# Expert activations of a mixture-of-experts layer written in blocks by the parity of their index

## The edit

VectorE's multiply reads its two operands in their own order, as before, but writes the even indices of each 256 columns as one block of 128 and the odd ones as the next. The transposes then read four blocks of 128 neighbouring columns. The count of instructions, their order and their waits are the same.

```diff
-                            tt(hid_e[f % 2], silu_e[f % 2], pass_tile_in(dve, ("u", f), i)[:, :], ALU.mult)\
+
+                            by_parity = [v.rearrange("p (h c k) -> p h c k", h=2, k=2)
+                                         for v in (silu_e[f % 2], pass_tile_in(dve, ("u", f), i)[:, :])]
+                            tt(hid_e[f % 2].rearrange("p (h k c) -> p h c k", h=2, k=2), *by_parity, ALU.mult)\
                                 .then_inc(emptied["d"], 1)
...
                     for n in range(4):
-
-                        rows = hid_e[f % 2][:, 256 * (n // 2):256 * (n // 2) + 256].rearrange("p (c k) -> p k c", k=2)
-                        turn_over(ps[:, P * n:P * n + P], rows[:, n % 2, :], P, filled if n == 3 else None)
+                        turn_over(ps[:, P * n:P * n + P], hid_e[f % 2][:, P * n:P * n + P], P, filled if n == 3 else None)
```

## What the kernel has to compute

```
def swiglu(x, wg, wu, wd):
    return (jax.nn.silu(x @ wg) * (x @ wu)) @ wd

def moe_swiglu(x, w_router, b_router, wg, wu, wd):
    ...
    for e in range(N_EXPERTS):
        out = out + gates[..., e:e + 1] * swiglu(x, wg[e], wu[e], wd[e]).astype(f32)
```

## Where the time went without the edit

| | |
|---|---|
| time, median of 3 runs | 1623.56 us (1622.9 to 1624.56) |
| the profiled execution's own time | 1620.61 us |
| its span in the trace | 1618.9 us |
| granted TensorE clock, mean | 0.985 of full speed |
| busy: PE, PEld | 1560.0 us (96%), 1358.0 us (84%) |
| busy: DVE, ACT, POOL | 1314.0 us (81%), 970.6 us (60%), 123.9 us (8%) |
| DMA, mean over the span | 288 GB/s |

### Its profile

How to read it: one execution, slowest core, us unless ns; L and a number is a source line. 1 busy time by engine, 2 the same in 40 slices (tenths; PEclk the granted TensorE clock), 3 DMA queues, 4 the chain that set the end, 5 groups by cost and what they waited for, 6 DMA issues and landing times.

```text
span 1618.9 us, 25086 instructions
## 1 busy us (share of the span) xinstructions
PE 1560.0 (96%) x9392; PEld 1358.0 (84%) x9392; DVE 1314.0 (81%) x1409; ACT 970.6 (60%) x877; POOL 123.9 (8%) x149
## 2 busy tenths in 40 slices
PE   7999999999999999999999999999999999999993
PEld 6897999999999897888888888888888888888882
DVE  5973767677677477988988989988988998989997
ACT  2123454443453536777777777777777777777772
POOL 3020000100012001010010010010010010011111
PEclk9999999999999999999999999999999999999997
DMA  8552567856465337999999999999999999999991
GB/s 219 141 134 95 174 193 225 274 173 196 120 163 122 108 117 296 384 367 374 395 371 376 377 382 379 391 381 370 373 383 376 388 371 378 378 383 380 406 377 29
DMA packets 153169, 466.15 MB, mean 288 GB/s; under 512 B 24008, under 2 KB 28088, under 8 KB 138750
## 3 DMA queue, kind: packets, MB, share of 16 engines
q1 hardware_dynamic: 142302, 436.23, 74.0%
q0 software_dynamic: 7424, 22.29, 5.0%
q10 hardware_dynamic: 3376, 6.73, 1.1%
HBM read 445.58 MB, written 17.72 MB: 286 GB/s over the span
## 4 chain that ended last, share of the span: by engine, by line
PE 85%; DVE 9%; ACT 3%; issue 2%; DMA 1%; ACTq 0%; DVEq 0%
PE bank L1804 82%; PE bank L1807 3%; DVE piece_lo L1116 3%; DVE ssm L1116 1%; ACT piece_hi L844 1%; DVE scr L1116 1%; ACT ssm L883 0%; DVE r_all L1116 0%; DVE w_lo L1116 0%; DVE wide L1520 0%; DMA wide<-in_x_prompt_dram 0%; DMA piece<-in_w_proj_b_dram 0%; DVE ssm L1762 0%; DVE ssm L1760 0%; DVE r_all L1466 0%
## 5 line engine op out<-in xcount | busy, mean ns | idle before, releaser
L1116 DVE TENSOR_TENSOR w_lo<-weights,w_hi 128x2048 fp32r<-128x2048 f32 x337 | 767.8, 2291 | 94.7 <-ACT w_hi L1048 94.4
L1048 ACT ACTIVATE w_hi<-weights 128x2048 fp32r<-128x2048 f32 x337 | 647.3, 1921 | 222.6 <-PE bank L1804 214.9
L1804 PE MATMUL bank<-w_hi,xg_hi 128*128 128x512 f32 x896 | 352.7, 394 | 2.4 <-DVE xg_lo L1116 1.7
L1804 PE MATMUL bank<-w_hi,xg_lo 128*128 128x512 f32 x896 | 349.8, 390 | 0.0
L1804 PE MATMUL bank<-w_lo,xg_hi 128*128 128x512 f32 x896 | 349.3, 390 | 0.0
L1116 DVE TENSOR_TENSOR piece_lo<-piece,piece_hi 128x1024 fp32r<-128x1024 f32 x126 | 150.7, 1222 | 79.4 <-ACT piece_hi L844 78.4
L844 ACT ACTIVATE piece_hi<-piece 128x1024 fp32r<-128x1024 f32 x126 | 129.8, 1055 | 119.8 <-PE bank L1804 78.4
L1804 PEld LDWEIGHTS bank<-w_hi,xg_hi 128*128 128x128 f32 x896 | 168.7, 188 | 38.4 <-DVE w_lo L1116 2.3
L1804 PEld LDWEIGHTS bank<-w_hi,xg_lo 128*128 128x128 f32 x896 | 168.3, 188 | 35.4
L1804 PEld LDWEIGHTS bank<-w_lo,xg_hi 128*128 128x128 f32 x896 | 168.5, 188 | 33.8
L1804 PE MATMUL bank<-w_hi,hidT_hi 128*128 128x512 f32 x448 | 176.9, 395 | 0.8 <-DVE w_lo L1116 0.8
(11 more groups left out here) (316 smaller groups left out, 1943.3 us busy)
## 6 DMA issues: line engine op xcount, KB each, us to landing
weights<-in_w_moe_gate_dram SPq DMA_DIRECT2D x113, 1024.0 KB, 7.3
weights<-in_w_moe_up_dram SPq DMA_DIRECT2D x112, 1024.0 KB, 7.5
weights<-in_w_moe_down_dram SPq DMA_DIRECT2D x112, 1024.0 KB, 7.3
piece<-in_w_in_dram SPq DMA_DIRECT2D x48, 512.0 KB, 4.5
piece<-in_w_ffn_gate_dram SPq DMA_DIRECT2D x22, 512.0 KB, 4.6
piece<-in_w_ffn_up_dram SPq DMA_DIRECT2D x22, 512.0 KB, 4.5
piece<-in_w_ffn_down_dram SPq DMA_DIRECT2D x22, 512.0 KB, 4.0
out_rows<-x_hi POOLq DMA_DIRECT2D x17, 512.0 KB, 5.5
```

Source lines behind the costliest of these rows:

```text
L1048: act.activation(w_hi[s % PAIRS][:, :], ring_slot[:, :], ACT.Copy).then_inc(w_hi_ready, 1)
L1116: return dve.tensor_tensor(out, a, b, op)
L1804: signals(pe.matmul(out, lhsT, rhs, start=start, stop=stop, skip_group_check=True), signal)
```

## Measured

| | before | after |
|---|---|---|
| median of 5 runs | 1623.74 us (1622.9 to 1625.43) | 1632.21 us (1631.58 to 1634.71) |
| span of the profiled execution | 1618.9 us | 1632.0 us |
| granted TensorE clock, mean | 0.985 | 0.982 |
| busy PE, DVE | 1560.0, 1314.0 us | 1566.8, 1329.5 us |

A forecast was written before the change was run, and what follows sets the result against it. The prediction took TensorE to bound the expert stage. From 1623.6 us it took 2.2 us for the transposes and added 9.6 us of stalls at 24 pairs, giving 1631; it predicted 1630 us, range 1620.5 to 1637.

The forecast's parts named there:

- TensorE bounds the stage, and VectorE has little slack at a slot: Expert stage: TensorE busy 889.09 of 890 us, VectorE 802.36 us, with slack on average but little at each slot.
- The transposes give back 2.2 us: TensorE's 224 hidden transposes: eight take 1.03 us contiguous instead of 1.11 strided; 28 groups x 0.08 = 2.2 us, all on the path.
- Each multiply grows by 0.38 us, a pair by 0.77: VectorE's scattered write: about 0.75 ns an element, so 0.38 us more per 512-column multiply, 0.77 per pair, which took 1.28.
- an operation in another part of the kernel: Line 1340, in-order read, scattered write: 618 ns for 256 elements, where a contiguous operation of 264 takes 428.
- A pair stalls TensorE by 0.4 us, 24 times, 9.6 us: Slot behind a pair: w_lo slack 0.3 to 0.4 us against 0.77 us longer; 24 pairs (8 passes of three) lose 9.6 us.
- the one that the forecast read: Pair whose next w_lo began at 1038.48 and ended near 1040.7; TensorE began that slot at 1041.08.
- the eight single chunks are absorbed: The 8 single chunks, outside the 24 pairs: their longer multiplies should be absorbed, adding nothing to the time.
- The sum: Whole kernel: 1623.6 - 2.2 + 9.6 = 1631 us; slower by over 0.2% given a chance of 0.54.
- The other outcome: VectorE's write turns out free, only the transposes' gain is left: 1621.4 us; within 0.2% given a chance of 0.36.

## Looking back

### Why the prediction was right, though it took all pairs to stall alike

**The main cause.** VectorE's multiply now writes neighbouring elements 512 bytes apart, and that makes it 1.10 instead of 0.68 us, and two in a row 2.05 instead of 1.28 us. Two of them stand in a row ahead of a `w_lo` that, at 22 of the 24 pairs, was done only 0.3 to 0.6 us before TensorE needed it. Now it is late and TensorE stops, which costs about 0.57 us at 15 pairs and 0.24 us at 7. With this write put alone into the kernel before (the transposes read as they did, and so take the wrong columns), the expert stage grew from 955.9 to 967.1 us and the time by a ratio of 1.0081; with the same blocks written in order the multiply was back at 0.68 us and the time at 1620.72 us, ratio 0.9983 (0.997 to 0.9995) to the kernel before.

**TensorE bounds the stage, and VectorE has little slack at a slot.** This reading was right. VectorE idled 88 of the 890 us looked at before, far more than the 56 x 0.42 = 24 us that were added, and the time still rose: with the two multiplies of a pair one slot apart, all that added work stayed and the kernel took 1621.59 us. The average idle time told nothing of this; the 0.3 us ahead of one slot did.

**The transposes give back 2.2 us.** The forecast counted the 224 transposes as 28 groups of eight and took 0.08 us from each. With the contiguous read alone, eight transposes took 1.03 instead of 1.11 us and the expert stage 953.7 instead of 955.9 us, 2.2 less. The measured time of that kernel, ratio 0.9995 (0.9981 to 1.0009), is too wide to confirm or deny so little; the traces carry this point.

**Each multiply grows by 0.38 us, a pair by 0.77.** The forecast read this off an operation in another part of the kernel that writes with 128 bytes between neighbours, 0.75 ns an element. One multiply grew by a little more, 1.10 - 0.68 = 0.42 us for 512 elements, 0.83 ns each; the pair grew by 2.05 - 1.28 = 0.77 us, as forecast, since the rows of the two overlap by more than before. That the write was the cause there and here was a guess at the time. The kernel that keeps the permutation but writes in order shows it for this multiply; of the other operation it was not tested. The Trainium skill, SBUF — State Buffer, in its section "Door 1: The DMA port swizzle", says that SBUF has lines of 16 bytes, that it takes two accesses to the same line for full bandwidth, and that each access which crosses to a new line pays. The slow write, which leaves its line at each element, and the free read of the operand in SBUF, whose step of 8 bytes leaves two elements in each line, both agree with it.

**A pair stalls TensorE by 0.4 us, 24 times, 9.6 us.** The write alone added 11.2 us to the stage, 11.2 / 24 = 0.47 us a pair in the mean, but no pair loses this. At 15 pairs, like the one that the forecast read, TensorE lost 0.56 to 0.61 us: its next product came 0.43 us late, which is the 0.4 of the forecast, and the one behind it 0.34 instead of 0.23 us later, which the forecast had no term for. At the third pair of the first seven passes the `w_lo` had been done 0.6 instead of 0.3 us early, and only 0.23 to 0.27 us were lost. In the last pass the second pair lost 0.70 us and the third next to nothing. That 24 x 0.4 came near the measured sum is partly luck: the forecast took one pair for all, and the smaller loss at the third pairs made up for most of what was missing at the others. That the eight single chunks are absorbed was right: at none of them did TensorE fall behind the kernel before.

**The sum.** 1623.6 - 2.2 + 9.6 gave 1631, and 1630 was forecast; 1632.21 us came out, inside the range of 1620.5 to 1637. With the measured sizes it is 11.2 - 2.2 = 9.0 us, against 8.5 us in the medians and 9.5 us in the stage, of which 0.9 us arose ahead of the first multiply. The other outcome that the forecast allowed for, a write that costs nothing and 1621.4 us, is what the kernel with the ordered write came to, at 1620.72 us.

### What to carry to other kernels

When a layout has to be permuted on the way, let the elementwise operation take its steps on the read side and write from front to back: here the same blocks cost 0.68 us that way and 1.10 us the other. Judge a longer instruction on an engine with idle time by the wait behind it, at the slot where it stands: 0.77 us more ahead of a slack of 0.3 us cost about 0.57 us each time, ahead of a slack of 0.6 us 0.24 us, and the same work with its second half moved one slot along cost almost nothing. Read the slack at every place where the pattern stands, not at one. Before making an operand contiguous for TensorE, compare the distance of starts, not the weight load: the load fell by 68 ns, the distance by 10.

### What was not expected of the hardware

A read of VectorE with a step of two elements, from SBUF and from an accumulator bank at once, cost nothing that shows (680 ns against 681 ns). Only this step was tried, so nothing is said of reads with wider ones. And a write that alternates between two blocks cost a little more per element (0.83 ns) than the operation that goes round eight (0.75 ns, an estimate from two groups of different operations), so there is no sign that a smaller number of blocks helps.
